# Attention pipeline with a skew of two units, and accumulation on ScalarE and GpSimd

**Trace summary.** How to read it: one execution, slowest core, us unless ns; L and a number is a source line. 1 busy time by engine, 2 the same in 40 slices (tenths; PEclk the granted TensorE clock), 3 DMA queues, 4 the chain that set the end, 5 groups by cost and what they waited for, 6 DMA issues and landing times.

```text
span 2875.1 us, 37300 instructions; the slowest of 8 cores (2859.1 to 2875.1 us)
## 1 busy us (share of the span) xinstructions
PE 2080.4 (72%) x12716; PEld 1085.8 (38%) x12716; DVE 938.7 (33%) x1158; ACT 938.2 (33%) x1553; POOL 502.9 (17%) x380
## 2 busy tenths in 40 slices
PE   3517777868853998989966058777776289797988
PEld 2203444444431444434333034444444134343433
DVE  5232554464451112120023335655555120202011
ACT  7312444353441313131215124544444121312121
POOL 0043000000001414141400420000000232323240
PEclk9958678778866999989986576677766689998999
DMA  7209991010013244434443041111000414343443
GB/s 221 46 0 110 110 106 31 21 17 16 16 33 99 92 141 147 142 142 145 166 159 103 0 59 23 30 12 32 21 16 1 132 59 161 132 161 128 156 163 125
DMA packets 110537, 249.82 MB, mean 87 GB/s; under 512 B 44304, under 2 KB 63760, under 8 KB 102160
## 3 DMA queue, kind: packets, MB, share of 16 engines
q1 hardware_dynamic: 50112, 210.17, 21.3%
q0 software_dynamic: 60240, 37.26, 11.5%
HBM read 261.59 MB, written 39.85 MB: 105 GB/s over the span
## 4 chain that ended last, share of the span: by engine, by line
PE 60%; DVE 12%; ACT 10%; issue 7%; DMA 6%; POOL 4%; DVEq 0%; ACTq 0%; SPq 0%; POOLq 0%
PE ps L228 57%; DVE acc L238 3%; DVE P L238 3%; PE ps L231 3%; ACT P L234 3%; DMA wo<-w_out 2%; ACT lnd L234 2%; DVE acc L253 1%; POOL attnN L238 1%; ACT junkA L234 1%; ACT rec L234 1%; DVE zc L238 1%; DMA out<-ot 1%; DMA xt<-x_own 1%; DMA wuz<-w_in 1%
## 5 line engine op out<-in xcount | busy, mean ns | idle before, releaser
L228 PE MATMUL ps<-hn2T,W1b 128*128 128x512 bf16 x2048 | 453.8, 382 | 17.4 <-ACT rl L234 13.5
L228 PE MATMUL ps<-W2b,aT 128*128 128x512 bf16 x2048 | 443.3, 379 | 0.0
L228 PE MATMUL ps<-hnT,wqkv 128*128 128x512 bf16 x1536 | 378.8, 413 | 84.8 <-ACT kT L251 45.9
L238 DVE TENSOR_TENSOR h<-h,ps 128x512 f32<-128x512 f32 (+1 forms) x96 | 83.1, 866 | 971.6 <-PE ps L228 971.6
L228 PE MATMUL ps<-P,vaug 128*128 128x128 bf16 x2304 | 256.9, 280 | 185.8 <-DVE P L238 169.5
L234 ACT ACTIVATE P<-ps 128x1024 bf16<-128x1024 f32 x288 | 290.8, 1024 | 255.2 <-PE ps L228 236.4
L238 POOL TENSOR_TENSOR aT<-rl 128x512 bf16<-128x512 f32 x256 | 270.8, 1058 | 425.9 <-ACT rl L234 425.1
L228 PEld LDWEIGHTS ps<-hn2T,W1b 128*128 128x128 bf16 x2048 | 200.2, 98 | 258.1 <-issue 25.9
L228 PEld LDWEIGHTS ps<-P,vaug 128*128 128x128 bf16 x2304 | 194.5, 125 | 265.2 <-issue 264.2
L228 PEld LDWEIGHTS ps<-W2b,aT 128*128 128x128 bf16 x2048 | 200.4, 98 | 241.6
L234 ACT ACTIVATE rl<-ps 128x512 f32<-128x512 f32 x256 | 152.6, 597 | 408.1 <-PE ps L228 405.3
(11 more groups left out here) (87 smaller groups left out, 1468.1 us busy)
## 6 DMA issues: line engine op xcount, KB each, us to landing
W1b<-w1s SPq DMA_DIRECT2D x64, 1024.0 KB, 5.2
W2b<-w2s SPq DMA_DIRECT2D x128, 512.0 KB, 4.1
xt<-x_own SPq DMA_DIRECT2D x32, 512.0 KB, 4.8
h<-x_own SPq DMA_DIRECT2D x32, 512.0 KB, 11.2
out<-ot SPq DMA_DIRECT2D x32, 512.0 KB, 2.9
wqkv<-w_in POOLq DMA_DIRECT2D x36, 256.0 KB, 6.6
xt<-x_halo SPq DMA_DIRECT2D x16, 512.0 KB, 5.0
w1s<-w_ff POOLq DMA_DIRECT2D x8, 1024.0 KB, 72.9
```

Source lines behind the costliest of these rows:

```text
L228: e.matmul(out, lhsT=lhsT, rhs=rhs, start=start, stop=stop), reads=reads, writes=writes)
L238: S.op(eng, lambda e, out=out, in0=in0, in1=in1, op=op: e.tensor_tensor(out=out, in0=in0, in1=in1, op=op), reads=reads, writes=writes)
```

**Timings so far.**

- time, median of 3 runs: 2878.66 us
- profiled execution: 2876.14 us
- span of its slowest core, 0: 2875.1 us
- granted TensorE clock, core 0: 0.811
- PE, DVE, ACT, POOL busy: 72%, 33%, 33%, 17% of the span
- chain that ended last: PE 60%, DVE 12%, ACT 10%
- 1700 to 1850 us (attention): PE busy, clock: 113.67 us, 0.69
- adds into `acc` on DVE: 192, from 291.9 to 2223.5 us, median 1080 ns

**Reference program.**

```python
hn = rms_norm(h, norm1_g)
proj = hn @ w_in                       # q, k, v (12 heads of 64), u, z
attn = mixture_of_dilations(q, k, v)   # three patterns, d = 1, 4, 16
gmlp = chunked_spatial_gating(u, z, ...)
mixed = concat([rms_norm(attn, attn_out_g), rms_norm(gmlp, gmlp_out_g)])
h = h + mixed @ w_out
h = h + square(relu(rms_norm(h, norm2_g) @ w_ff1)) @ w_ff2
return rms_norm(h, final_norm_g)
```

**Patch.** The skew goes from one unit to two, the QK bank pairs from two to three (banks 0 to 5), and the P buffers from three to four. The output of P·V has one bank pair (6, 7) instead of two. ScalarE copies it out, into `acc` in the first pattern and into one of four `otmp` buffers in the others, from where GpSimd adds it to `acc`. The projections rotate over six banks. Phase A loads two blocks of rows in one transfer, into three double buffers instead of four single ones.

```diff
-                            b = kb % NXB
-                            dma("sp", xt[b][:], src, [], [("xt", b)])
+                            if kb % 2 == 0:
...
+                                dma("sp", xt[bq][:], src.rearrange("(j p) f -> p j f", p=128), [], [("xt", bq, 0), ("xt", bq, 1)])
...
-                        P2 = [alloc(ST, "P2_%d" % i, [128, 2, 512], BF16) for i in range(3)]
+                        P2 = [alloc(ST, "P2_%d" % i, [128, 2, 512], BF16) for i in range(4)]
+                        otmp = [alloc(ST, "otmp%d" % i, [128, 512], F32) for i in range(4)]
...
                         def proj_bank():
                             bank_rr[0] += 1
-                            return 3 + bank_rr[0] % 3
+                            return bank_rr[0] % 6
...
-                                    sA = 2 * (pu_rr[0] % 2)
+                                    sA = 2 * (pu_rr[0] % 3)
                                     pu_rr[0] += 1
-                                    pt = pt_rr[0] % 3
+                                    pt = pt_rr[0] % 4
...
-                                    if half == 0:
-                                        og_rr[0] += 1
-                                    ob = 4 + 2 * (og_rr[0] % 2)
+                                    ob = 6
...
                                             if pi == 0:
-                                                cp("dve", dst, src, [("pf", ob + hh)], [("acc", hh)])
+                                                cp("act", dst, src, [("pf", ob + hh)], [("acc", hh)])
                                             else:
-                                                tt("dve", dst, dst, src, ALU.add, [("pf", ob + hh), ("acc", hh)], [("acc", hh)])
-
-                                SKEW = 1
+                                                oi_ = og_rr[0] % 4
+                                                og_rr[0] += 1
+                                                cp("act", otmp[oi_][:].rearrange("p (q i) -> p q i", i=128), src, [("pf", ob + hh)], [("otmp", oi_)])
+                                                tt("pool", dst, dst, otmp[oi_][:].rearrange("p (q i) -> p q i", i=128), ALU.add,
+                                                   [("otmp", oi_), ("acc", hh)], [("acc", hh)])
+
+                                SKEW = 2
```

More of the change, by code:

```diff
@@ L296, in build_program @@
                     with contextlib.ExitStack() as SA:
-                        NXB = 4
+                        NXB = 3
                         g1bc = alloc(SA, "g1bc", [128, 1024], F32)
-                        xt = [alloc(SA, "xt%d" % i, [128, 1024], F32) for i in range(NXB)]
-                        xs = [alloc(SA, "xs%d" % i, [128, 1024], BF16) for i in range(NXB)]
+                        xt = [alloc(SA, "xt%d" % i, [128, 2, 1024], F32) for i in range(NXB)]
+                        xs = [alloc(SA, "xs%d" % i, [128, 1024], BF16) for i in range(4)]
                         junk = alloc(SA, "junkA", [128, 1024], BF16)
@@ L305, in build_program @@
                         dma("sp", g1bc[:], g1_d, [], [("g1bc",)])
+                        xctr = [0]
+                        xbuf_of = {}
                         def A1(kb):
[L308 to L312, removed]
-                            b = kb % NXB
-                            dma("sp", xt[b][:], src, [], [("xt", b)])
-                            act(junk[:], xt[b][:], AF.Square, [("xt", b)], [("junkA",), ("ssA", kb)],
+                            if kb % 2 == 0:
+                                if kb < 16:
+                                    src = (x_halo if s == 0 else x_own)[kb * 128:(kb + 2) * 128, :]
+                                else:
+                                    r0 = s * 2048 + (kb - 16) * 128
+                                    src = x_own[r0:r0 + 256, :]
+                                bq = xctr[0] % NXB
+                                xctr[0] += 1
+                                xbuf_of[kb] = bq
+                                xbuf_of[kb + 1] = bq
+                                dma("sp", xt[bq][:], src.rearrange("(j p) f -> p j f", p=128), [], [("xt", bq, 0), ("xt", bq, 1)])
+                            bq = xbuf_of[kb]
+                            j = kb % 2
+                            b = kb % 4
+                            act(junk[:], xt[bq][:, j, :], AF.Square, [("xt", bq, j)], [("junkA",), ("ssA", kb)],
                                 accum_out=ssA[:, kb:kb + 1])
@@ L318, in A1 @@
                                        ("ssA", kb), ("lnA", kb), ("rsA", kb))
-                            stt("dve", xs[b][:], xt[b][:], rsA[:, kb:kb + 1], g1bc[:], ALU.mult, ALU.mult,
-                                [("xt", b), ("rsA", kb), ("g1bc",)], [("xs", b)])
+                            stt("dve", xs[b][:], xt[bq][:, j, :], rsA[:, kb:kb + 1], g1bc[:], ALU.mult, ALU.mult,
+                                [("xt", bq, j), ("rsA", kb), ("g1bc",)], [("xs", b)])
                         def A2(kb):
-                            b = kb % NXB
+                            b = kb % 4
                             tb = kb % 2
```

**Outcome.** The kernel now needs 1.3% less time.

The change makes the kernel 1.3% faster: 2841.34 us against 2880.22 us (medians), a ratio of 0.987 with a 95% interval of 0.986 to 0.988. Times and ratios here leave out executions in which one die ran at a lower clock than the other; where that left a single execution, only its time is given.

A forecast was written before the change was run, and what follows sets the result against it. The prediction took TensorE to set the end of the attention stage, stopped by handovers. Savings of 166 us against 192 us of new waits gave +26 us; it predicted 2900 us, range 2805 to 2975.

The forecast's parts named there:

- the deeper skew: P·V in attention: only the first P·V of each of 36 passes still waits for P, about 126 us less.
- the six projection banks: Projections in attention: most of TensorE's 45.9 us wait behind ScalarE's evictions goes, say 40 us less.
- the single pair of output banks: P·V output: ScalarE must copy both banks out before the next group's P·V, about 112 us more in all.
- The later transposes: Between passes: transposes on the same two banks start some 1.2 us later, 36 times, 43 us more.
- The stall of the first pair: First pair's adds: GpSimd's queue holds casting transfers until 337 us, four buffers cover two groups, about 37 us stall.
- Phase A at zero: Phase A's loads: no change in time, since its transfers are hardly waited for.
- GpSimd's add: Accumulation into acc: each add should take about 1058 ns, like GpSimd's 128x512 product.
- the slower case: GpSimd's add takes 2.5 us beside VectorE, outlasting 96 groups: 67 us more, about 2970 us; slower by over 2%: 0.3.

**Why the prediction was wrong.**

The forecast was 2900 us, 21 us slower than before; the kernel came out at 2841.34 us, 39 us faster. The range, 2805 to 2975 us, held it; the direction did not. The forecast was a sum of five terms: -126 us for the deeper skew (the QK matmuls now run two units of work ahead of P·V, not one), -40 for the six projection banks, +112 for the single pair of output banks, +43 for the next pass's transposes, which use the same pair, and +37 for adds that stand behind transfers on GpSimd's queue in the first pair of heads. (P·V is the product of the attention weights P with v. Each of the twelve pairs of heads in the two spans has three passes, 36 in all.)

**The main cause of the gain is one line: the projections of k, v and q rotate over six PSUM banks in place of three.** Put alone into the kernel before, it gave 2819.62 us against 2880 (ratio 0.979, 0.975 to 0.983); taken out of the changed kernel, it left 2907.84 us, slower than before (1.007). At the end of a pair ScalarE works 11 us on the division, and the evictions of the next pair's projections queue behind it. Three banks run full after 7 us of matmuls. The prediction had seen this wait and took 40 us of the 45.9 that the profile of the kernel before shows as TensorE's wait for ScalarE's evictions. With the line alone that wait fell by just this much, to 5.4 us. The line alone was worth 60 because other waits of TensorE fell too: the projections' wait for VectorE's last adds from 11.4 to 4.3 us, and the idle time ahead of P·V by 12.3 us (185.8 to 173.5). TensorE's busy time in total did not fall (2080.4 and 2083.0 us). In the changed kernel the time from each pair's first projection matmul to its last, with the gap ahead, shrank by 51.6 us, but only 18 of them are the wait that the prediction named: it is still 27.9 us, since the division begins later there (with all accumulation back on VectorE it was 10.6). The others are the wait for VectorE's last adds, which is gone, and 20.5 us by which the projection matmuls were busy less (378.8 to 358.3). That 40 came near 51.6 is in part luck.

**The step that turned the sign is the one on the single pair of output banks.** The prediction charged 112 us for TensorE's wait for ScalarE's copies: 1.6 us per pair of copies with handovers, as if P·V could not start before both were out. In the trace P·V waited 74.8 us for them (85.5 for the copies into the buffers `otmp`, less 41.4 for a stall in the first pair that is another matter, and 30.7 for those into `acc`). The two copies took 1.07 us back to back, and the first matmul started when the first bank was free. With 74.8 in place of 112 the sum would have been -11 us instead of +26.

The gain of the deeper skew was set a little too low: the wait for P fell from 169.5 to 26.8 us, by 142.7 and not 126. The first P·V of a pass still waits, as foreseen, but less (26.3 us in all in place of 45.3), as the QK matmuls of one more unit now stand ahead of it. On the other side P·V's matmuls gave back 25 us by running longer (256.9 to 281.9 us busy), a term that the prediction did not have. All in all the passes, with the time ahead of their first P·V and without the stalled one, got 17.7 us shorter; the three terms for the skew, the output pair and the transposes had made them 29 us longer.

**The later transposes were counted too often.** The transposes of the next pass wait for the copies, and 1.2 us were charged 36 times. The first pass of each pair has its projections in front, so the banks are long free: the time ahead of its first P·V stayed at 47 us in total. Only the other 24 passes paid: 14.4 us behind the copies into `acc`, 1.2 each, and 8.9 us behind those into `otmp`, 0.7 each; 23.3 us in place of 43.

**The stall of the first pair was right.** Foreseen were 37 us, from the casting transfers that hold GpSimd's queue until 337 us; the trace has 41.42 us. With that pair's adds alone moved to VectorE the kernel took 2798.32 us, 43.0 less.

**Phase A at zero was about right**: all that lies outside attention gave 5.7 us, and over the five kernels with the new transfers it took 1716.1 to 1727.3 us, against 1721.8 before. No run changed the transfers alone, nor the number of P buffers. **GpSimd's add** took 1.65 us on average, not 1.06, nor the 2.5 us of the slower case; since the copies free the banks, it did not hold up the groups. At the end of a pair it did cost something, since the division starts after the last add, 2.4 us behind the last P·V and not 1.2: the projections took 384.1 us, against 363.2 with the same six banks and all accumulation on VectorE.

What the rest of the change is worth besides the banks: with skew, buffers and moved accumulation in place and the stall away, 2798.32 us against 2819.62 with the banks alone, a gain of 21 us (ratios to the kernel before 0.970 and 0.979); with the stall, a loss of 22 (2841.34 against 2819.62). The parts hold each other up. With the skew back at one unit the changed kernel took about 2940 us, and with the skew of two but the accumulation back on VectorE 2958 us, both slower than before: one output pair must be emptied fast, and a skew of one does not hide the chain of exponential and product (TensorE waited 161.9 us for P with it).

**What to carry to other kernels.**

When an engine has a block of its own work between two stages, count the PSUM banks that the next stage may fill meanwhile: their matmul time should cover the time until the first eviction. Here 24 matmuls took 7.18 us and left a wait; 48 took 11.00 us and covered the division alone, but not a division that begins later behind GpSimd's adds. The three added banks were idle just then. Before work goes to another engine's queue, look at what already stands in that queue in every stage, transfers waiting to be issued above all. And price a release of buffers by the first one that comes free, not by the last.

**What the runs showed of the hardware.**

TensorE's clock gave with one hand and took with the other. Busy time by stretches, of a pair's projections and of its first pass; the granted clock is the third figure from the end. First the kernel before:

```profile
533.40:576.10 42.70, 38.54 (x164) 16.75 (x165) 13.04 (x18) 15.81 (x26) 0.00 (x0) 0.91 0.11 33
576.10:591.40 15.30, 8.48 (x148) 6.45 (x146) 10.23 (x16) 9.36 (x10) 2.64 (x3) 1.00 0.54 52
```

Then the same kernel with six banks alone:

```profile
521.20:558.60 37.40, 35.97 (x166) 16.09 (x164) 13.99 (x19) 15.76 (x26) 0.26 (x1) 0.97 0.14 39
558.60:575.20 16.60, 10.79 (x148) 8.22 (x146) 10.43 (x17) 9.36 (x10) 2.63 (x3) 0.78 0.50 48
```

The columns are the stretch and its length; the busy time and count of PE, PEld, DVE, ACT and POOL; then the granted clock, the DMA share and GB/s. Without the wait in them these projections stood at 0.97 of full speed, not 0.91. But then the clock fell to its lower level (1.2 GHz of 2.4) within the following pass, where the kernel before still had it full: eight P·V matmuls went from 0.61 us to 1.01, as TensorE's timeline of that pass with six banks shows:

```profile
565.46 0.61 PE L228 MATMUL ps<-P,vaug 128*128 128x128 bf16 x8 [1.23 <-DVE P L238]
...
568.51 1.01 PE L228 MATMUL ps<-P,vaug 128*128 128x128 bf16 x8
```

Over the whole kernel six banks took 21.3 us off the projections' busy time, and P·V and QK got 20.8 us longer (256.9 to 272.1 and 208.2 to 213.8). So only the idle time stayed gained.

GpSimd's adds held up VectorE's products. In the changed kernel's timeline:

```profile
447.90 3.05 POOL L238 TENSOR_TENSOR acc<-acc,otmp 128x512 f32<-128x512 f32 x2 [8.22 <-ACT otmp L251]
...
449.43 2.06 DVE L238 TENSOR_TENSOR P<-P,wt 128x1024 bf16<-128x1024 bf16 x1 [1.36 <-ACT P L234]
...
451.65 0.69 DVE L238 TENSOR_TENSOR P<-P,wt 128x1024 bf16<-128x1024 bf16 x1 [0.15 <-ACT P L234]
```

The product that began in the middle of two GpSimd adds took 2.06 us, the next one, begun with GpSimd idle, 0.69. Over the kernel the mean product went from 691 to 856 ns, and it was 693 again in the kernel with all accumulation on VectorE. The Trainium skill says in "SBUF — State Buffer", section "SBUF: two separate sides", that VectorE and GpSimd share a pair of SBUF ports, that one of them holds it for a whole instruction when VectorE reads two SBUF inputs and GpSimd reads SBUF, and that the other waits; the trace agrees, since the long product ended 0.54 us after the second add (451.49 against 450.95). With the skew of two TensorE waited only 26.8 us for P all the same.
